# An encoder block on one core: the front in four quarters of the modulation, contraction outermost for head 0, and the x tiles issued from ScalarE's queue

## The chip, the cores and the metric

The kernel runs on one core of a Trainium2 chip. The metric is the device time of one execution in microseconds (us). Before the change it is 2497.02 us, the median of three runs (2496.67, 2497.02, 2499.35). Five engines work beside each other, each through its own list of instructions in order: PE (TensorE, matmuls), DVE (VectorE), ACT (ScalarE), POOL (GpSimd) and SP (SyncE, which here only issues transfers). They wait for each other through counting semaphores. Transfers run on 16 DMA engines that all queues share.

## The reference

An encoder block on x (512 tokens, 2048 features), all in float32, conditioned by a vector c:

```
mod = silu(c) @ w_ada + b_ada            # w_ada: 2048 x 12288, six parts of 2048
sh1, sc1, gt1, sh2, sc2, gt2 = split(mod, 6)
h = rmsnorm(x, g_norm1) * (1 + sc1) + sh1
x = x + gt1 * hybrid_mixer(h)            # proj = h @ w_in; 4 mLSTM heads, both directions
                                         # (q and k through a width-5 convolution and silu),
                                         # windowed attention of 8 heads with rope; then @ w_out
h = rmsnorm(x, g_norm2) * (1 + sc2) + sh2
x = x + gt2 * swiglu(h)                  # w_gate, w_up, w_down, 5632 wide
return rmsnorm(x, g_final)
```

Nothing of the mixer can start before h, and h needs two of the six parts of mod, sh1 and sc1: the product of a vector with a 2048 x 4096 matrix of 33.6 MB.

## The kernel before

**The matrix products.** Each weight matrix is read from HBM in slots of 1 MB (tile wraw, two buffers). ACT copies a slot rounded to float32r (whi), another engine subtracts for the rest (wlo; POOL up to the attention, DVE from there on), and PE forms hi x hi, hi x lo and lo x hi (`mm3`, lines 1376 to 1380). Activations are split the same way (h_hi, h_lo). A matmul has 128x128 weights and 512 columns.

**The modulation.** DVE multiplies each row block of w_ada by its element of silu(c) and adds it to the tile acc (128 x 2048; lines 796 and 799); PE then sums over the partitions. For sh1 and sc1 this goes in two halves of 16 transfers of 1 MB each: half 0 holds the first 1024 columns of both parts, half 1 the others. A half over, PE transposes acc in 16 pieces (line 1422), DVE reduces these (815), adds the bias and the gain (866, 850), and makes eight of the 16 tiles of h: hf in float32 on DVE (857), h_hi on ACT (521), h_lo on DVE (877). The other four parts of mod are accumulated later, in operations spread over the heads (lines 1071, 1074), the attention and the output projection.

**What sets the order.** All of it is written out by hand; there is no scheduler. SP issues the 13 small constants first, then the w_ada transfers with the four x tiles after numbers 0, 3, 8 and 11 (`XLOAD`), through a ring of four buffers; each waits until DVE has used the buffer (`ada_acc`). ACT squares an x tile for its mean square (499), then copies its transposes from PSUM (502), and comes to the next tile only then. DVE takes the mean square of a tile two w_ada operations after the tile's number and normalises it (825) one operation later.

**Head 0.** Its columns of w_in come in slots of 8 row blocks x 256 columns, in the order q, k, v (first half of the contraction), the gates, q, k, v (second half), o twice (`BODY0`). PE does the first three slots with half 0 of h. DVE works out the gates (`gate_rows_`, lines 917 to 964) while PE is still in the second halves; PE transposes the result (`gate_columns`, 1489), DVE runs the convolutions of q and k (`conv`, 1041 and 1044; `silu`, 1054), PE turns v (`turn_v`). Then the loop over heads 1 to 3 begins with the slot of its first weights; in this trace that is the matmul at 242.35 us. From there on the order of the heads is the same in both kernels.

## Time and profile before

| quantity | value |
|---|---|
| median of three runs | 2497.02 us |
| profiled execution, span | 2496.3 us |
| PE busy | 2325.1 us, 93% of the span |
| DVE busy | 1211.0 us, 49% |
| ACT busy | 636.9 us, 26% |
| POOL busy | 297.4 us, 12% |
| bytes read and written | 317 MB |

The page gives the profiled execution by its span, from the first to the last instruction; the median of the runs is 0.7 us above it. PE is busy nearly all the time except in the first tenth: there the busy tenths of the page's second part begin with 1 and 6, and the share of the DMA engines with 8 and 8. A line of the timeline view gives the start, the time, the engine and line, the output and inputs, how many instructions were merged, and in brackets how long the engine was idle before and what released it.

### The profile page before, as it was taken

Reading aid. Unit: us, or ns where it says so; the run is one execution under the profiler, and the core shown is the slowest. Engines: PE = TensorE matmul, PEld = TensorE weight load, DVE = VectorE, ACT = ScalarE, POOL = GpSimd, SP = SyncE. Lnnn points to the kernel's source line nnn. Section 1 sums busy time; section 2 is a strip of 40 time slices with the busy share of each in tenths; the row PEclk is TensorE's granted clock in tenths of the full one; section 3 lists DMA queues with packets and bytes.
Section 4 is the critical chain, followed back from the end, with each engine's and each line's share of the span. In section 5 each row is a group of like instructions: output and inputs, shape, how many; then the busy total and the mean of one; then the engine's idle time right before and its main releaser. Section 6 shows DMA issues by size and latency. Waiting matters only on the chain.

```text
span 2496.3 us, 26411 instructions
## 1 busy us (share of the span) xinstructions
PE 2325.1 (93%) x10515; PEld 1924.3 (77%) x10515; DVE 1211.0 (49%) x1395; ACT 636.9 (26%) x720; POOL 297.4 (12%) x100
## 2 busy tenths in 40 slices
PE   1677999999997899899999999999999999999997
PEld 1556878787886788788888888888888888888876
DVE  6878464656567545743333333334343434343334
ACT  2231323223235421332121212121221222222222
POOL 0221333333431111100000000000000000000003
PEclk9888999999998999999999999999999999999998
DMA  8855434253453255133323332332233223323322
GB/s 341 281 176 185 154 133 168 101 185 116 154 206 115 102 184 214 58 102 101 100 86 100 101 97 88 101 101 92 93 101 101 90 95 101 101 86 99 101 94 92
DMA packets 148211, 317.79 MB, mean 127 GB/s; under 512 B 5296, under 2 KB 52672, under 8 KB 138816
## 3 DMA queue, kind: packets, MB, share of 16 engines
q1 hardware_dynamic: 148160, 317.10, 37.1%
q8 instruction: 34, 0.56, 0.1%
q14 instruction: 17, 0.14, 0.0%
HBM read 312.88 MB, written 4.19 MB: 127 GB/s over the span
## 4 chain that ended last, share of the span: by engine, by line
PE 80%; DVE 12%; DMA 3%; issue 3%; ACT 2%; POOL 1%; DVEq 0%; SPq 0%; ACTq 0%; POOLq 0%
PE ps L1378 25%; PE ps L1379 25%; PE ps L1380 25%; DMA araw<-in_w_ada 3%; DVE acc L799 2%; DVE qk L1044 2%; DVE acc L1074 1%; PE ps L1508 1%; DVE qk L1041 1%; PE ps L1521 1%; PE ps L1519 1%; PE ps L1616 1%; DVE h_lo L877 0%; DVE hf L857 0%; DVE sm L1168 0%
## 5 line engine op out<-in xcount | busy, mean ns | idle before, releaser
L1281 DVE TENSOR_TENSOR wlo<-wraw,whi 128x2048 fp32r<-128x2048 f32 x130 | 298.0, 2292 | 609.1 <-ACT whi L732 609.1
L1378 PE MATMUL ps<-f_hi,whi 128*128 128x512 f32 x1408 | 548.8, 390 | 3.7 <-DVE f_lo L1296 2.6
L1379 PE MATMUL ps<-f_lo,whi 128*128 128x512 f32 x1408 | 548.3, 389 | 0.0
L1380 PE MATMUL ps<-f_hi,wlo 128*128 128x512 f32 x1408 | 548.2, 389 | 0.0
L732 ACT ACTIVATE whi<-wraw 128x2048 fp32r<-128x2048 f32 x130 | 248.9, 1915 | 923.7 <-PE ps L1380 923.7
L1378 PEld LDWEIGHTS ps<-f_hi,whi 128*128 128x128 f32 x1408 | 264.7, 188 | 59.5 <-issue 3.2
L1380 PEld LDWEIGHTS ps<-f_hi,wlo 128*128 128x128 f32 x1408 | 264.7, 188 | 55.0
L1379 PEld LDWEIGHTS ps<-f_lo,whi 128*128 128x128 f32 x1408 | 264.8, 188 | 54.7
L1378 PE MATMUL ps<-h_hi,whi 128*128 128x512 f32 x720 | 288.5, 401 | 19.2 <-DVE h_lo L877 15.7
L1379 PE MATMUL ps<-h_lo,whi 128*128 128x512 f32 x720 | 283.8, 394 | 0.0
L1380 PE MATMUL ps<-h_hi,wlo 128*128 128x512 f32 x720 | 283.5, 394 | 0.0
L1378 PE MATMUL ps<-a_hi,whi 128*128 128x512 f32 x704 | 274.8, 390 | 2.2 <-DVE a_lo L1313 2.2
L1380 PE MATMUL ps<-a_hi,wlo 128*128 128x512 f32 x704 | 274.6, 390 | 0.0
L1379 PE MATMUL ps<-a_lo,whi 128*128 128x512 f32 x704 | 274.5, 390 | 0.0
L437 POOL TENSOR_TENSOR wlo<-wraw,whi 128x2048 fp32r<-128x2048 f32 x45 | 211.0, 4688 | 446.2 <-ACT whi L513 446.2
L1320 DVE SCALAR_TENSOR_TENSOR xT<-ps,mod,xT 128x512 f32<-128x512 f32 x176 | 131.7, 750 | 194.3 <-PE ps L1380 194.3
L475 POOL COPY ssum<-sqt 128x512 f32<-128x512 f32 x2 | 4.4, 2216 | 1479.2 <-ACT sqt L709 1479.2
L1378 PEld LDWEIGHTS ps<-h_hi,whi 128*128 128x128 f32 x720 | 137.7, 191 | 51.4 <-POOL wlo L437 9.4
L513 ACT ACTIVATE whi<-wraw 128x2048 fp32r<-128x2048 f32 x45 | 86.0, 1911 | 336.6 <-PE ps L1380 300.9
L1380 PEld LDWEIGHTS ps<-h_hi,wlo 128*128 128x128 f32 x720 | 137.3, 191 | 29.4
L1379 PEld LDWEIGHTS ps<-h_lo,whi 128*128 128x128 f32 x720 | 137.6, 191 | 27.7
L1378 PEld LDWEIGHTS ps<-a_hi,whi 128*128 128x128 f32 x704 | 132.6, 188 | 30.0 <-DVE a_lo L1313 2.6
(237 smaller groups left out, 2352.0 us busy)
## 6 DMA issues: line engine op xcount, KB each, us to landing
araw<-in_w_ada SPq DMA_DIRECT2D x80, 1024.0 KB, 5.8
wraw<-in_w_in SPq DMA_DIRECT2D x45, 1024.0 KB, 5.3
wraw<-in_w_gate SPq DMA_DIRECT2D x44, 1024.0 KB, 5.2
wraw<-in_w_up SPq DMA_DIRECT2D x44, 1024.0 KB, 5.2
wraw<-in_w_down SPq DMA_DIRECT2D x44, 1024.0 KB, 5.0
wraw<-in_w_out SPq DMA_DIRECT2D x16, 1024.0 KB, 7.3
wraw<-in_w_ada SPq DMA_DIRECT2D x8, 1024.0 KB, 10.2
xst<-in_w_ada SPq DMA_DIRECT2D x8, 1024.0 KB, 6.0
```

Of the source, the lines that this page charges most:

```text
L437: pool.tensor_tensor(wlo[par][:], wraw[par][:], whi[par][:].bitcast(F32), ALU.subtract)\
L513: A(whi[par][:], wraw[par][:], ACT.Copy).then_inc(whi_ok, 1)
L732: A(whi[par][:], wraw[par][:], ACT.Copy).then_inc(vhi_ok, 1)
L799: V_.scalar_tensor_tensor(out=acc[:], in0=slot[:], scalar=csil[:, kt:kt + 1], in1=acc[:], op0=ALU.mult, op1=ALU.add).then_inc(ada_acc, 1)
L1041: ch.link(V_.tensor_scalar(qk[:, t, :], convin[:, t, 0:S], cols[:, bass.ds(tile + C_WC, 1)], cols[:, bass.ds(tile + C_BC, 1)], ALU.mult, A ...
L1044: ins = V_.scalar_tensor_tensor(out=qk[:, t, :], in0=convin[:, t, k:k + S], scalar=cols[:, bass.ds(tile + (C_WC + 16 * k), 1)], in1=qk[:, ...
L1074: V_.scalar_tensor_tensor(out=acc[:], in0=araw[par][:], scalar=csil[:, kt:kt + 1], in1=acc[:], op0=ALU.mult, op1=ALU.add).then_inc(ada_acc, 1)
L1281: V_.tensor_tensor(wlo[k % 2][:], wraw[k % 2][:], whi[k % 2][:].bitcast(F32), ALU.subtract)\
L1320: V_.scalar_tensor_tensor(out=xT[:, t, :], in0=ps[bank + i][:], scalar=mod[:, 5, t:t + 1], in1=xT[:, t, :], op0=ALU.mult, op1=ALU.add).the ...
L1378: pe.matmul(o, w_hi, m_hi, start=first, stop=False)
L1379: pe.matmul(o, w_hi, m_lo, start=False, stop=False)
L1380: return pe.matmul(o, w_lo, m_hi, start=False, stop=last)
```

## The change

- **The modulation goes in quarters.** 512 columns of both parts each; eight pairs of row blocks (1 MB, as two transfers with rows of 2 KB) in place of 16 transfers with rows of 4 KB a half. A pair is two DVE operations of 128 x 1024 on one half of acc (`ada_pair`). PE sums a quarter by eight matmuls with a column of ones (`ada_columns`) in place of 16 transposes, and DVE adds the bias right from PSUM. Then four tiles of h are made, hf now on ACT.
- **Head 0's q, k and v go contraction outermost.** Eight front slots of two row blocks x 768 columns (`front_slot`); six PSUM banks accumulate at a time. The slots of quarter n are issued behind its pairs 4 and 5. Their wlo is made by DVE (`front_lo`) after pairs 6 and 7, not by POOL.
- **The constants and x are issued from ACT's queue**, 13 and then 4 transfers, before ACT's first activation; the x tiles have four buffers of their own. SP starts with w_ada.
- **DVE's order at the start:** mean square n, pair n, normalise n, for n = 0 to 3, then the angles of rope.
- **After the front** PE does the gates and the two o slots; DVE does the convolutions ahead of `gate_rows_`; `gate_columns` and `turn_v` stand behind both. The eight operations of w_ada in head 0 are gone from there: each later part moves up, and 24 in place of 16 operations lie in the attention and the output projection (`LATE_OP`), with one of PE's sums of 16 transposes moved from head 0 to there.

```diff
-        XLOAD = (0, 3, 8, 11)
-        RING0 = [wraw[0], wraw[1], araw[0], araw[1]]
-        RING1 = [xst[0], xst[1], araw[0], araw[1]]
-
-        BODY0 = [(0, 0), (1, 0), (2, 0), None, (0, 1), (1, 1), (2, 1), (3, 0), (3, 1)]
+        RING = [fr0, fr1, araw[0], araw[1]]
+        FRONT = 8
+        FCOLS = 3 * HD
+        FBANK = (0, 1, 2, 3, 6, 7)
+        ADA0 = 64
...
+        LATE_OP = [0, 1, 2, 3, 4, 4, 5, 5, 7, 7, 8, 8, 9, 9, 10, 10, 11, 11, 12, 12, 13, 13, 14, 15]
+        LATE_LD = [0, 1, 2, 3, 4, 4] + [LATE_OP[n - 2] + 2 for n in range(6, 24)]
...
-            def w_slot0(s):
-
-                g, kk = BODY0[s]
-                w_slot(s % 2, s, slice(g * 1024, g * 1024 + 256), kk)
-
+            def front_slot(s):
+
+                if s >= 2:
+                    sp.wait_ge(wlo_ok, s - 1)
+                for k in range(2):
+                    sp.dma_start(wraw[s % 2][:, k * FCOLS:(k + 1) * FCOLS].rearrange("p (g c) -> p g c", g=3),
+                                 w_in[0, s * 256 + k * P:s * 256 + (k + 1) * P, 0:3 * 1024].rearrange(
+                                     "p (g c) -> p g c", g=3)[:, :, 0:HD]).then_inc(w_ld[s % 2], 16)
 
             for n in range(32):
-                ring = RING1 if n >= 16 else RING0
+                quarter, pair = n // 8, n % 8
                 if n >= 4:
-                    sp.wait_ge(ada_acc, n - 3)
-                if n in (16, 17):
-                    sp.wait_ge(xT_ps, 4 * (n - 13))
-                sp.dma_start(ring[n % 4][:].rearrange("p (q c) -> p q c", q=2),
-                             w_ada[0, n % 16 * P:(n % 16 + 1) * P, 0:2 * D].rearrange(
-                                 "p (q h c) -> p q h c", q=2, h=2)[:, :, n // 16, :]).then_inc(ada_ld[n % 4], 16)
-                if n in XLOAD:
-                    tb = XLOAD.index(n)
-                    if tb >= 2:
-                        sp.wait_ge(xT_ps, 4 * (tb - 1))
-                    sp.dma_start(xst[tb % 2][:], x[0, tb * P:(tb + 1) * P, :]).then_inc(x_ld[tb % 2], 16)
...
+                    sp.wait_ge(ada_acc, 2 * (n - 3))
+                for k in range(2):
+                    sp.dma_start(RING[n % 4][:, k * 1024:(k + 1) * 1024].rearrange("p (q c) -> p q c", q=2),
+                                 w_ada[0, pair * 256 + k * P:pair * 256 + (k + 1) * P, 0:2 * D].rearrange(
+                                     "p (q h c) -> p q h c", q=2, h=4)[:, :, quarter, :]).then_inc(ada_ld[n % 4], 16)
+                if pair in (4, 5):
+                    front_slot(2 * quarter + pair - 4)
+            sp.wait_ge(wlo_ok, 7)
+            sp.dma_start(w3(wraw[0], 16), w_in[0, :, COL_G:COL_G + P].rearrange("(k p) c -> p k c", p=P))\
+                .then_inc(w_ld[0], 16)
+            for kk in range(2):
+                w_slot((1 + kk) % 2, 9 + kk, slice(3 * 1024, 3 * 1024 + HD), kk)
...
-                sp.wait_ge(ada_acc, 32 + m - 1)
+                sp.wait_ge(ada_acc, m + (ADA0 - 1))
                 sp.dma_start(araw[par][:], w_ada[0, kt * P:(kt + 1) * P, q]).then_inc(ada_ld[2 + par], 16)
...
+                act.dma_start(dst, src).then_inc(const_ld, 16)
+            for n in range(TB):
+                act.dma_start(xst[n][:], x[0, n * P:(n + 1) * P, :]).then_inc(x_ld[n], 16)
...
             for tb in range(TB):
-                act.wait_ge(x_ld[tb % 2], 16 * (tb // 2 + 1))
+                act.wait_ge(x_ld[tb], 16)
                 if tb:
                     act.wait_ge(ssq_ok, tb)
-                A(junk[:], xst[tb % 2][:], ACT.Square, accum_out=ssq[:, tb:tb + 1]).then_inc(ssq_ok, 1)
+                A(junk[:], xst[tb][:], ACT.Square, accum_out=ssq[:, tb:tb + 1]).then_inc(ssq_ok, 1)
...
+            for quarter in range(4):
+                for s in (2 * quarter, 2 * quarter + 1):
+                    if s >= 2:
+                        act.wait_ge(w_used, 2 * (s - 1))
+                    hi(s, s % 2, 2 * (s // 2 + 1), 2 * FCOLS)
+                act.wait_ge(mod_ok, quarter + 1)
+                for kt in range(4 * quarter, 4 * quarter + 4):
+                    if kt >= 4:
+                        act.wait_ge(hlo_ok, kt - 3)
+                    A(hf[:, kt % 4, :], xnT[:, kt, :], ACT.Identity, scale=mod[:, 1, kt:kt + 1],
+                      bias=mod[:, 0, kt:kt + 1]).then_inc(hf_ok, 1)
                     A(h_hi[:, kt, :], xnT[:, kt, :], ACT.Identity, scale=mod[:, 1, kt:kt + 1],
                       bias=mod[:, 0, kt:kt + 1]).then_inc(hhi_ok, 1)
...
+            def first():
+
+                act.wait_ge(w_used, 14)
+                hi(8, 0, 9)
+                for t in range(4):
+                    evac(convin[:, t, 2:2 + S], FBANK[t], tile_done(0, t // 2, t % 2))
+                for i in range(2):
+                    evac(vT[:, i, :], 6 + i, tile_done(0, 2, i))
+                act.wait_ge(w_used, 16)
+                hi(9, 1, 9)
+                conv_sigmoids(0, 5)
+                conv_sigmoids(0, 6)
+                act.wait_ge(w_used, 18)
+                hi(10, 0, 10)
+                gates()
+                for s in (11, 12):
+                    act.wait_ge(w_used, 2 * (s - 1))
+                    hi(s, s % 2, s // 2 + 5)
+                exp_minus_m()
+                turned_v(0)
...
-            def h_half(half):
-
-                ada_take0(half)
...
+            def ada_pair(n):
+
+                quarter, pair = n // 8, n % 8
+                half = slice(quarter % 2 * 1024, quarter % 2 * 1024 + 1024)
+                dve.wait_ge(ada_ld[n % 4], 32 * (n // 4) + 32)
...
+                    else:
+                        dve.wait_ge(ada_acc, 2 * n + k)
+                        V_.scalar_tensor_tensor(out=acc[:, half], in0=slot, scalar=csil[:, kt:kt + 1],
+                                                in1=acc[:, half], op0=ALU.mult, op1=ALU.add).then_inc(ada_acc, 1)
...
+            def front_lo(s):
+
+                dve.wait_ge(whi_ok, s + 1)
+                V_.tensor_tensor(wlo[s % 2][:, 0:2 * FCOLS], wraw[s % 2][:, 0:2 * FCOLS],
+                                 whi[s % 2][:, 0:2 * FCOLS].bitcast(F32), ALU.subtract).then_inc(wlo_ok, 1)
...
+            def h_quarter(quarter):
+
+                part = slice(4 * quarter, 4 * quarter + 4)
+                dve.wait_ge(ada_sum0, quarter + 1)
...
-                        h_float(kt + 1)
+                    dve.wait_ge(hf_ok, kt + 1)
                     dve.wait_ge(hhi_ok, kt + 1)
-                    V_.tensor_tensor(h_lo[:, kt, :], hf[:, kt % 2, :], h_hi[:, kt, :].bitcast(F32), ALU.subtract)\
+                    V_.tensor_tensor(h_lo[:, kt, :], hf[:, kt % 4, :], h_hi[:, kt, :].bitcast(F32), ALU.subtract)\
                         .then_inc(hlo_ok, 1)
...
+            for n in range(32):
+                quarter, pair = n // 8, n % 8
+                if n < TB:
+                    mean_square(n)
+                ada_pair(n)
+                if n < TB:
+                    normalise(n)
+                if n == 3:
                     trig()
...
-                if n % 16 == 15:
-                    h_half(n // 16)
+                if pair >= 6:
+                    front_lo(2 * quarter + pair - 6)
+                if pair == 7:
+                    h_quarter(quarter)
...
-            body(0, "first")
+            conv_pair(0, 0)
+            gates_in()
+            conv_pair(0, 2)
+            select(0)
+            gate_rows_()
+            gate_columns()
...
-                if v >= 4:
-                    ada_b(v % 2, 48, v, 8 + v % 8, v % 8 == 0, 16 * (8 + 24 + v // 2 + 1))
                 if v == 7:
                     for b in range(4):
-                        ada_take(40 + b, 4 + 6, 4 + b)
+                        ada_take(20 + b, 3 + 6, 4 + b)
+                if v == 11:
+                    for b in range(4):
+                        ada_take(24 + b, 4 + 6, b)
+                for n in range(4, 24):
+                    if LATE_OP[n] == v:
+                        ada_late(n)
...
+            def ada_columns(quarter):
+
+                pe.wait_ge(ada_acc, 16 * (quarter + 1))
+                for j in range(8):
+                    c = quarter % 2 * 1024 + j * P
+                    last = pe.matmul(ps[5][:, 8 * quarter + j:8 * quarter + j + 1], acc[:, c:c + P], ones[:, 0:1],
+                                     start=True, stop=True)
+                last.then_inc(ada_sum0, 1)
...
+            for s in range(FRONT):
+                if s % 2 == 0:
+                    ada_columns(s // 2)
+                pe.wait_ge(wlo_ok, s + 1)
+                for k in range(2):
+                    kt = 2 * s + k
                     pe.wait_ge(hlo_ok, kt + 1)
...
+                    for t in range(6):
+                        c = k * FCOLS + t * P
+                        last = mm3(ps[FBANK[t]][:], whi[s % 2][:, c:c + P], wlo[s % 2][:, c:c + P], h_hi[:, kt, :],
+                                   h_lo[:, kt, :], kt == 0, kt == KT - 1)
+                        if k == 1 and t in (2, 5):
+                            last.then_inc(w_used, 1)
+            pe.wait_ge(wlo_ok, 9)
...
-                if v == 7:
+                if v == 6:
                     pe.wait_ge(c_add, 4)
-                    ada_turn(10, (4, 5, 6, 7))
+                    ada_turn(13, (4, 5, 6, 7))
+                if v == 10:
+                    pe.wait_ge(c_add, 8)
+                    ada_turn(14, (0, 1, 2, 3))
                 if v == 14:
```

Where DVE's order moves at the start, up to the first normalised tiles (acc is the modulation's sum, tiny holds the mean squares, xst the x tiles, fr, wraw and araw the ring). Before:

```order
L786 COPY cols<-ps 128x272
L789 TENSOR_TENSOR csil<-cols,tiny 128x16
L796 TENSOR_SCALAR acc<-wraw_66,csil 128x2048
L799 SCALAR_TENSOR_TENSOR acc<-wraw_67,csil,acc 128x2048
L799 SCALAR_TENSOR_TENSOR acc<-araw_72,csil,acc 128x2048
L820 TENSOR_SCALAR tiny<-tiny 128x1
L830 CAST ang<-posi 128x512
L831 TENSOR_SCALAR ang<-ang,invf 128x512
L799 SCALAR_TENSOR_TENSOR acc<-araw_73,csil,acc 128x2048
L825 TENSOR_SCALAR xst_95<-xst_95,tiny 128x2048
```

And now, the same engine and place:

```order
L798 COPY cols<-ps 128x272
L801 TENSOR_TENSOR csil<-cols,tiny 128x16
L823 TENSOR_SCALAR tiny<-tiny 128x1
L865 TENSOR_SCALAR acc<-fr_95,csil 128x1024
L868 SCALAR_TENSOR_TENSOR acc<-fr_95,csil,acc 128x1024
L828 TENSOR_SCALAR xst_98<-xst_98,tiny 128x2048
L823 TENSOR_SCALAR tiny<-tiny 128x1
L868 SCALAR_TENSOR_TENSOR acc<-fr_96,csil,acc 128x1024 x2
L828 TENSOR_SCALAR xst_99<-xst_99,tiny 128x2048
L823 TENSOR_SCALAR tiny<-tiny 128x1
```

A mean square (tiny) stands ahead of the pair of its own number, where it stood behind two later operations.

DVE at the end of head 0, where the convolutions (qk) stand; acol are the gates' columns read from PSUM. Before, the rows of the gates were done by then:

```order
L968 COPY acol<-ps 128x504
L1074 SCALAR_TENSOR_TENSOR acc<-araw_72,csil,acc 128x2048
L1074 SCALAR_TENSOR_TENSOR acc<-araw_73,csil,acc 128x2048
L1041 TENSOR_SCALAR qk<-convin,cols 128x512
L1044 SCALAR_TENSOR_TENSOR qk<-convin,cols,qk 128x512 x4
L1041 TENSOR_SCALAR qk<-convin,cols 128x512
L1044 SCALAR_TENSOR_TENSOR qk<-convin,cols,qk 128x512 x4
L1054 SCALAR_TENSOR_TENSOR qk<-qk,Pt 128x512 x2
L1083 TENSOR_REDUCE modp<-ps 128x4 x2
```

Now, on the same engine (gsb are the gates, li the first of their rows, both read from PSUM):

```order
L1064 SCALAR_TENSOR_TENSOR qk<-qk,Pt 128x512 x2
L923 TENSOR_SCALAR gsb<-ps,bgate 16x512
L1051 TENSOR_SCALAR qk<-convin,cols 128x512
L1054 SCALAR_TENSOR_TENSOR qk<-convin,cols,qk 128x512 x4
L1051 TENSOR_SCALAR qk<-convin,cols 128x512
L1054 SCALAR_TENSOR_TENSOR qk<-convin,cols,qk 128x512 x4
L1064 SCALAR_TENSOR_TENSOR qk<-qk,Pt 128x512 x2
L985 COPY sel_58<-ident 64x128 x2
L929 COPY li<-ps 32x512
L930 COPY li<-ps 32x512
```

The chain of the gates has moved behind all four convolutions, and the w_ada operations have left.

ACT in head 0 (whi is a slot's high part, convin and vT are read from PSUM, az and acol belong to the gates, Pt holds the sigmoids of the convolutions). Before:

```order
L543 ACTIVATE convin<-ps 128x512 x2
L513 ACTIVATE whi_68<-wraw_66 128x2048
L513 ACTIVATE whi_69<-wraw_67 128x2048
L543 ACTIVATE convin<-ps 128x512 x2
L513 ACTIVATE whi_68<-wraw_66 128x2048
L543 ACTIVATE vT<-ps 128x512 x2
L538 ACT_TABLE_LOAD
L538 ACTIVATE acol<-acol 128x144
L620 ACT_TABLE_LOAD
L620 ACTIVATE Pt<-qk 128x512 x2
```

Now:

```order
L509 ACTIVATE whi_68<-wraw_66 128x2048
L539 ACTIVATE convin<-ps 128x512 x4
L539 ACTIVATE vT<-ps 128x512 x2
L509 ACTIVATE whi_69<-wraw_67 128x2048
L580 ACT_TABLE_LOAD
L580 ACTIVATE Pt<-qk 128x512 x4
L509 ACTIVATE whi_68<-wraw_66 128x2048
L528 ACTIVATE az<-az 64x512
L530 ACT_TABLE_LOAD
L530 ACTIVATE az<-az 64x512
```

All four sigmoids now stand ahead of the high part of slot 10, the second o slot.

## Rows read from the trace of the kernel before

**Rows 1.** Windows view: stretch, its us, busy us and instructions by engine, PEclk, DMA share, GB/s.

```profile
0.00:158.06 158.06, 69.96 (x287) 54.99 (x288) 127.57 (x110) 42.72 (x51) 27.16 (x21) 0.85 0.84 301
158.06:242.35 84.29, 69.04 (x301) 56.25 (x300) 64.61 (x86) 20.23 (x20) 23.26 (x5) 0.89 0.41 137
860.00:1010.00 150.00, 148.73 (x698) 124.16 (x697) 75.09 (x53) 31.18 (x24) 20.36 (x10) 1.00 0.55 199
```

**Rows 2.** Chain of waits, window 0 to 260: start, us, what.

```profile
41.33 8.44 DMA araw<-in_w_ada
```

**Rows 3.** Timeline of DVE in the front.

```profile
23.18 0.15 DVE L820 TENSOR_SCALAR tiny<-tiny 128x1 f32<-128x1 f32 x1
...
26.48 1.28 DVE L825 TENSOR_SCALAR xst<-xst,tiny 128x2048 f32<-128x2048 f32 x1
...
28.59 2.15 DVE L838 SCALAR_TENSOR_TENSOR ang<-kf,ang 128x512 f32<-128x512 f32 x3
...
42.42 2.34 DVE L799 SCALAR_TENSOR_TENSOR acc<-araw,csil,acc 128x2048 f32<-128x2048 f32 x1
44.86 2.35 DVE L799 SCALAR_TENSOR_TENSOR acc<-wraw,csil,acc 128x2048 f32<-128x2048 f32 x1
```

**Rows 4.** Timeline of ACT in the front.

```profile
32.18 1.90 ACT L499 ACTIVATE junk<-xst 128x2048 f32<-128x2048 f32 x1
33.98 0.19 ACT L499 ACTIVATION_READ_ACCUMULATOR junk<-xst 128x1 f32 x1
...
75.56 5.73 ACT L521 ACTIVATE h_hi<-xnT,mod 128x512 fp32r<-128x512 f32 x8
```

**Rows 5.** Timeline of SP's queue: the first issue of an x tile.

```profile
6.95 0.47 SPq L330 DMA_DIRECT2D xst<-in_x  x1
```

**Rows 6.** DMA view: packets, MB, share of 16 engines; windows 1300:1500, then 300:420.

```profile
q1 hardware_dynamic: 10013, 19.89, 30.4%
...
q1 hardware_dynamic: 9476, 16.80, 39.9%
```

**Rows 7.** The page's groups: wlo on DVE; busy us, mean ns, idle before.

```profile
L1281 DVE TENSOR_TENSOR wlo<-wraw,whi 128x2048 fp32r<-128x2048 f32 x130 | 298.0, 2292 | 609.1 <-ACT whi L732 609.1
```

**Rows 8.** Windows view: PE at its slow and at its full clock.

```profile
80.94:86.20 5.26, 5.25 (x12) 3.77 (x12) 5.23 (x4) 2.16 (x2) 3.02 (x1) 0.50 0.68 219
100.00:120.00 20.00, 20.00 (x90) 16.55 (x89) 19.38 (x7) 2.69 (x2) 4.68 (x1) 1.00 0.89 293
```

**Rows 9.** Timeline of PE: sum of a half, gate columns, first slot of head 1.

```profile
140.32 3.93 PE L1422 MATMUL ps<-ident,acc 128*128 128x128 f32 x16 [17.25 <-DVE acc L799]
...
201.00 4.48 PE L1489 MATMUL ps<-ident,arow 64*128 64x36 f32 x20 [7.08 <-DVE arow L964]
205.29 1.90 PE L1489 MATMUL ps<-ident,az 64*128 64x36 f32 x8
...
242.35 0.79 PE L1378 MATMUL ps<-h_hi,whi 128*128 128x512 f32 x1 [2.57 <-POOL wlo L437]
```

**Rows 10.** Timeline of DVE from the last tile of h to the convolutions.

```profile
156.77 1.29 DVE L877 TENSOR_TENSOR h_lo<-hf,h_hi 128x512 fp32r<-128x512 f32 x2
...
166.53 0.68 DVE L919 COPY li<-ps 32x512 f32<-32x512 f32 x1 [6.28 <-PE ps L1483]
...
176.04 4.71 DVE L938 TENSOR_TENSOR_SCAN mx<-aa,blm 64x128 f32<-64x128 f32 x1
...
180.97 0.48 DVE L938 TENSOR_TENSOR_SCAN mx<-aa,blm 64x128 f32<-64x128 f32 x1
...
200.80 0.14 DVE L964 COPY arow<-arow 1x1 f32<-1x1 f32 x1
...
228.44 3.11 DVE L1044 SCALAR_TENSOR_TENSOR qk<-convin,cols,qk 128x512 f32<-128x512 f32 x4
...
235.08 1.47 DVE L1054 SCALAR_TENSOR_TENSOR qk<-qk,Pt 128x512 f32<-128x512 f32 x2
```

**Rows 11.** Timeline of POOL: the low part of a slot.

```profile
175.53 4.93 POOL L437 TENSOR_TENSOR wlo<-wraw,whi 128x2048 fp32r<-128x2048 f32 x1 [9.75 <-ACT whi L513]
```

355 lines of the change are left out of this document (130 added, 225 removed).

## The prediction

> **What bounds the kernel now.** The first view is the one by windows [rows 1]. In the output projection PE is busy 148.7 of 150 us: what the change adds there counts only as PE's own work. In the front, up to the end of the last h_lo at 158.06 [rows 10], PE is busy 70 of 158 us, DVE 128, and the DMA engines 84% of the time; from there to the first slot of head 1 at 242.35 [rows 9] PE is busy 69 of 84. The chain of waits [rows 2] shows what binds the front: DVE's additions into acc, and between them waits for the next w_ada transfer, of 8.4 us for instance. So the front is near the limit of DMA and not far from DVE's. Every later stage begins where it ends, and the order of the heads stays. I therefore work out one number, the time at which head 1's first slot starts, and compare it with 242.35.
>
> **Start to the first normalise.** Before, x tile 0 was issued at 6.95 behind the constants [rows 5]. 13 issues of about 0.45 us on ACT give the same 6.9. But SP has by then queued four pairs, 4.2 MB, from 0.75 on. Rows of 2 KB run at 19.89 MB in 30.4% of 200 us = 327 GB/s [rows 6], so a pair takes 3.2 us, the four 12.8 (until about 15). If the queues share the engines equally, 1 MB of x lands at about 15; if x is last, at 18. I take 16, with both ends kept. ACT squares it in 2.1 us [rows 4]: DVE's mean square at 18.2.
> The Trainium skill, "DMA: Bandwidth & Descriptors" (Issuing engines are not separate DMA queues), says that transfers from different issuing engines interleave on the same 16 DMA engines and that a second queue saves only issue time. No run so far has two queues; by this rule alone x would land at 15, and the sum below would be 1 us less.
>
> **The x tiles, a new wait on DVE.** ACT squares tile n+1 only after it has copied the transposes of tile n, which need DVE's normalise of n. Before, that normalise ended at 27.76 [rows 3] and the next square at 34.17 [rows 4]: 6.4 us. DVE did w_ada operations meanwhile, since its mean square stood later. Now the mean square stands ahead of the pair, and DVE, which is in order, waits 6.4 us three times, with pairs and transfers queued behind it.
> A pair: 2048 elements take 2.35 us [rows 3], 512 take 3.11/4 = 0.75 with their gap [rows 10], so 1024 take 1.29, an estimate on the line between them (half of 2.35, 1.18, is the other end). With gaps of 0.10 and 0.03 a pair takes 2.7 us, the first of a quarter 2.1, since its first operation has one input (half of 1.28, [rows 3]).
> A round is 0.2 + 2.7 + 1.3 + 6.4 = 10.6 us. The first normalise ends at 18.2 + 0.2 + 2.1 + 1.3 = 21.8, the fourth at 21.8 + 3 x 10.6 = 53.6.
>
> **Rest of quarter 0.** The angles 7.5 us (2.15 for three chained operations, [rows 3], twice, and seven short ones near 0.45), pairs 4 to 7 10.8, two front_lo of 1536 columns 1.75 each (0.75 x 2.29, [rows 7], and a start), 2.2 for whi of slot 0, which ACT reaches only after the sines: 24 us, so 77.6.
>
> **The four tiles of h.** PE sums after an idle stretch, so at the slow clock: 16 passes took 3.93 us [rows 9], twice the time at the full clock; front_lo hides 1.75, and 0.3 to 2.3 remain: I take 1.5. Bias and gain 0.45. hf is now on ACT beside h_hi, 0.72 each [rows 4], so a tile comes every 1.43 us while DVE's h_lo takes 0.69 [rows 10]: DVE waits for ACT. 4 x 1.43 + 0.7 + 0.3 of handshakes. Sum 8.7, of which DVE works 3. Quarter 0 ends at 86.3.
>
> **Quarters 1 to 3.** 2.1 + 7 x 2.7 = 21.0; front_lo 3.5; h 8.7; and a wait on DMA. Pair n+4 is issued when pair n is used up. From then until pair 14 has landed three pairs and two front slots must pass (0.79 MB each, 2.2 us at the 351 GB/s of [rows 6] for rows of 1 KB and 8 KB mixed): 14.0 us and 1.9 of latency, against four to five pairs of DVE's work. That leaves 2.7 us, between none and 4. Sum 35.9 each; the last h_lo ends at 86.3 + 3 x 35.9 = **194**, 36 us later than before.
> What the change gains is inside this sum: no hf on DVE, no POOL operation beside DVE in the front, PE's slots in DVE's shadow. The DMA wait shrinks, since DVE is the later one nearly everywhere.
>
> **From the last tile to head 1.** The quarter's first h_lo ends 4.3 us before the last, at 189.7. PE then has two slots, 72 matmuls. At the full clock 20.0/90 = 0.22 us each, at the granted 0.50 twice that; twelve ran slow after an idle stretch [rows 8]. 12 x 0.44 + 60 x 0.225 = 18.8: PE's front ends at T = 208.5. Counted from T: evacuation, whi of slot 9 and POOL's wlo of slot 9 (4.5 to 4.9, [rows 11]) end at 8.2. The second convolution stands in that stretch. A DVE operation with two inputs that starts while POOL works ends after it, as the 4.71 us for 0.48 of a scan show, begun inside POOL's 175.53 to 180.46 [rows 10, 11]. So convolutions 0 and 1 (3.6 each) and their silu (1.47, [rows 10]) end at 12, the gates are read by 13, convolutions 2 and 3 with silu end at 22. ACT does the four sigmoids ahead of whi of slot 10, whose wlo is therefore late too, but PE has the first o slot meanwhile.
> The rows of the gates took 200.9 - 166.5 = 34.4 us [rows 10], in it three such stops behind POOL of 4.2 to 4.3: 21.6 of its own. Now wlo of slots 10, 11 and 12 fall into it, 2.5 + 4 + 4.5 = 11 us. They end at T + 54.6. Gate columns 6.3 [rows 9], the copy 0.7, turn_v 1.0, handshakes 0.3: head 1 starts at T + 63, **271.5**, against 242.35: **+29 us**. Before, the gates ran in the shadow of PE's second halves; now they stand behind all of the front and the convolutions, and PE waits for them.
>
> **Later stages.** 16 transposes more in the output projection, 2.0 us at the full clock (half of [rows 9]), where PE is the bound. Eight transfers more raise the DMA share there from 55% to about 70%: hidden, but in the worst case a slot comes late, up to 6 us in all. I take 2. Sum: span 2496.3 + 29 + 2 = 2527.3, with the 0.7 between span and median **2528 us**.
>
> **Rivals.** (a) *A late start and a crowded projection*: ACT's issues take twice SP's 0.45 us (+7), or x comes last (+2), and the projection loses its 6: 2537 to 2548. For: two queues at once are new. Against: the bytes ahead of x are bounded by four pairs. (b) *A cheaper front*: pairs at twice 1.18 without gaps (-9), no DMA wait (-8), or POOL outside the gates' chain (-7 to -11): 2504 to 2519. For: 1024 columns are nowhere in the trace. Against: the sum uses the gaps that it shows. (c) *Faster after all*: DMA binds, as before, and not DVE. 32 pairs x 3.2 + x 10.4 + front slots 17.9 = 131 us; pair 31 lands at 133, and with two front_lo, the last pairs and h the last tile is done by 148. The tail of 77.5 then ends at 225, and the time is 2528 - 46 = 2482. The point from which it decides: a last h_lo before 163 makes the kernel faster. DVE would have to lose over 30 us of the sum; the waits for squares (19) and for ACT's tiles (23) are 42, but program order holds both. (d) *No change*: 29 us lost in the front and won back to within 5; nothing in the profile pays that.
>
> **Chances.** The forecast, 2519 to 2537: 0.62. (a) 0.14, (b) 0.16, (c) 0.05, (d) 0.03. A measurement can tell 0.2%, 5 us, from no change. Slower is the forecast, (a) and (b): 0.92; same 0.03; faster 0.05. The range takes in the forecast and the nearer half of (a) and of (b): 2512 to 2543, leaving out about 0.2.
>
> **What will show it.** DVE idle before the mean squares at the start, three times near 6.4 us, released by ACT; h_lo paced by ACT near 1.43 us; the last h_lo near 194; PE idle over 10 us before the gate columns; the first slot of head 1 near 271; later stages as long as before to 3 us. The forecast is wrong if the last h_lo ends before 163, if DVE does not wait for the squares, or if the stage of the heads changes its length.

## The result: 2524.4 us, and the profile after

The changed kernel takes 2524.44 us (median of four runs, 2523.63 to 2525.78) against 2496.85 us (four runs): 1.0108 times as long, with an interval of 1.0093 to 1.0123. The profiled execution spans 2521.9 us, against 2496.3 before.

The windows view of the changed kernel, cut at the end of its last h_lo (191.98) and at the first slot of head 1 (269.75); the third row is a stretch of the output projection, as the third of [rows 1] (columns as there):

```profile
0.00:191.98 191.98, 89.78 (x357) 74.23 (x358) 118.13 (x124) 56.64 (x70) 7.52 (x16) 0.85 0.70 243
191.98:269.75 77.77, 59.53 (x249) 48.22 (x247) 51.87 (x90) 20.36 (x21) 23.46 (x5) 0.85 0.28 95
885.60:1035.60 150.00, 150.00 (x713) 125.61 (x712) 96.76 (x65) 31.19 (x24) 20.46 (x10) 1.00 0.69 253
```

The front ends 33.9 us later than before, and the tail behind it is 6.5 us shorter (77.8 in place of 84.3). Head 1 starts 27.4 us later, the span is 25.6 us longer. So all of the loss lies in the front, and there neither DVE (busy 118 of 192 us) nor the DMA engines (0.70) are full; before, they were at 128 of 158 us and 0.84 [rows 1].

What DVE waits for, in its timeline (start, time, line, output and inputs; in brackets how long it was idle before and what released it). First the mean squares and normalisations of x, the counterpart of [rows 3]:

```profile
20.05 0.15 DVE L823 TENSOR_SCALAR tiny<-tiny 128x1 f32<-128x1 f32 x1 [3.60 <-ACT junk L495]
...
29.83 0.15 DVE L823 TENSOR_SCALAR tiny<-tiny 128x1 f32<-128x1 f32 x1 [6.45 <-ACT junk L495]
...
40.09 0.15 DVE L823 TENSOR_SCALAR tiny<-tiny 128x1 f32<-128x1 f32 x1 [6.38 <-ACT junk L495]
...
52.96 1.28 DVE L828 TENSOR_SCALAR xst<-xst,tiny 128x2048 f32<-128x2048 f32 x1
...
78.18 0.23 DVE L882 TENSOR_TENSOR mod<-ps,cols 128x4 f32<-128x4 f32 x2 [2.00 <-PE ps L1433]
...
80.26 0.69 DVE L890 TENSOR_TENSOR h_lo<-hf,h_hi 128x512 fp32r<-128x512 f32 x1 [1.66 <-ACT h_hi L522]
81.67 0.69 DVE L890 TENSOR_TENSOR h_lo<-hf,h_hi 128x512 fp32r<-128x512 f32 x1 [0.72 <-ACT h_hi L522]
```

Two of the three waits of 6.4 us for ScalarE's squares (the third stands before the tile of 52.96); then, in the last three rows, the end of quarter 0: 2.00 us for PE's sums, 1.66 for the first tile from ACT, 0.72 for each further one. The same pattern comes in the other quarters, with a wait for w_ada in the middle:

```profile
102.59 2.61 DVE L868 SCALAR_TENSOR_TENSOR acc<-araw,csil,acc 128x1024 f32<-128x1024 f32 x2 [1.86 <-DMA araw<-in_w_ada]
...
191.29 0.69 DVE L890 TENSOR_TENSOR h_lo<-hf,h_hi 128x512 fp32r<-128x512 f32 x1 [0.72 <-ACT h_hi L522]
```

The tail, the counterpart of [rows 9 to 11], in the timeline of DVE:

```profile
210.46 7.33 DVE L1054 SCALAR_TENSOR_TENSOR qk<-convin,cols,qk 128x512 f32<-128x512 f32 x4
...
228.62 0.67 DVE L929 COPY li<-ps 32x512 f32<-32x512 f32 x1
...
231.48 3.18 DVE L931 SCALAR_TENSOR_TENSOR az<-zz 64x512 f32<-64x512 f32 x1
...
238.09 5.99 DVE L944 TENSOR_TENSOR_SCAN bb<-ones,zz 64x128 f32<-64x128 f32 x4
...
249.24 4.87 DVE L956 TENSOR_TENSOR az<-bb,mx 32x512 f32<-32x512 f32 x1
...
260.96 0.14 DVE L974 COPY arow<-arow 1x1 f32<-1x1 f32 x1
```

The low parts of slots 9 to 12 in the timeline of POOL, same stretch:

```profile
210.58 5.09 POOL L417 TENSOR_TENSOR wlo<-wraw,whi 128x2048 fp32r<-128x2048 f32 x1 [4.96 <-ACT whi L509]
229.59 4.53 POOL L417 TENSOR_TENSOR wlo<-wraw,whi 128x2048 fp32r<-128x2048 f32 x1 [13.93 <-ACT whi L509]
239.15 4.65 POOL L417 TENSOR_TENSOR wlo<-wraw,whi 128x2048 fp32r<-128x2048 f32 x1 [5.03 <-ACT whi L509]
248.97 4.60 POOL L417 TENSOR_TENSOR wlo<-wraw,whi 128x2048 fp32r<-128x2048 f32 x1 [5.17 <-ACT whi L509]
```

The gate columns and the first slot of head 1 in the timeline of PE:

```profile
261.16 4.48 PE L1479 MATMUL ps<-ident,arow 64*128 64x36 f32 x20 [14.22 <-DVE arow L974]
...
269.75 0.78 PE L1393 MATMUL ps<-h_hi,whi 128*128 128x512 f32 x1
```

Each long row on DVE (7.33 for four additions that take 3.11 elsewhere, 3.18 for one operation, 5.99 for four scans, 4.87 for one sum) holds an operation that began under a POOL row and lasts until 0.3 to 0.6 us after that row's end; in the first it is the second addition, which the chain of waits has from 211.24 for 4.99 us. PE stands idle for 14.22 us before the gate columns; behind these and the transposes of v head 1 begins.

### The profile page after: what moved, and what is told of

Its sections match the earlier page's. It is cut to its first block, busy times and chain, and to the rows that moved or that the text cites. A ratio compares the mean times of both kernels' runs of the same rounds, so it can differ in the third digit from the quotient of the medians.

```text
span 2521.9 us, 26554 instructions
## 1 busy us (share of the span) xinstructions
PE 2337.3 (93%) x10547; PEld 1937.3 (77%) x10547; DVE 1196.8 (47%) x1409; ACT 655.9 (26%) x743; POOL 273.2 (11%) x94
## 4 chain that ended last, share of the span: by engine, by line
PE 80%; DVE 11%; issue 3%; ACT 3%; DMA 2%; POOL 0%; ACTq 0%; DVEq 0%; SPq 0%; POOLq 0%
PE ps L1393 24%; PE ps L1394 24%; PE ps L1395 24%; DVE acc L868 2%; DVE qk L1054 2%; DMA araw<-in_w_ada 1%; PE ps L1498 1%; DVE acc L1084 1%; DVE qk L1051 1%; PE ps L1511 1%; PE ps L1509 1%; PE ps L1433 1%; PE ps L1610 1%; PE ps L1421 1%; PE ps L1411 0%
## 5 line engine op out<-in xcount | busy, mean ns | idle before, releaser
L744 ACT ACTIVATE whi<-wraw 128x2048 fp32r<-128x2048 f32 x130 | 248.9, 1915 | 923.7 <-PE ps L1395 923.7
L417 POOL TENSOR_TENSOR wlo<-wraw,whi 128x2048 fp32r<-128x2048 f32 x39 | 183.9, 4716 | 508.9 <-ACT whi L509 508.9
L509 ACT ACTIVATE whi<-wraw 128x2048 fp32r<-128x2048 f32 (+1 forms) x47 | 86.3, 1838 | 292.9 <-PE ps L1395 248.6
```

Of the source, the lines that this page charges most:

```text
L417: pool.tensor_tensor(wlo[par][:], wraw[par][:], whi[par][:].bitcast(F32), ALU.subtract)\
L509: A(whi[par][:, 0:width], wraw[par][:, 0:width], ACT.Copy).then_inc(whi_ok, 1)
L744: A(whi[par][:], wraw[par][:], ACT.Copy).then_inc(vhi_ok, 1)
```

## The experiments

Each e kernel is the changed kernel with one thing altered; the c kernels put several together. "Last h_lo" is the end of its row on DVE, "head 1" the start of its first slot on PE, both from the profiled execution. e4 and e5 leave the front as it is in the changed kernel and have 193.08 and 192.63 there in place of 191.98, so a difference of about 1 us in one of these columns says nothing.

| kernel | median, us | ratio to the kernel before | last h_lo | head 1 |
|---|---|---|---|---|
| before | 2496.9 | 1 | 158.06 | 242.35 |
| changed | 2524.4 | 1.0093 to 1.0123 | 191.98 | 269.75 |
| e1, squares first | 2505.8 | 1.0019 to 1.0048 | 172.66 | 249.54 |
| e2, constants and x from SP | 2519.4 | 1.0070 to 1.0104 | 186.23 | 263.23 |
| e3, h between pairs | 2498.9 | 0.9998 to 1.0017 | 165.22 | 241.81 |
| e4, low parts on DVE | 2517.8 | 1.0066 to 1.0100 | 193.08 | 263.27 |
| e5, gates before a convolution | 2521.1 | 1.0076 to 1.0110 | 192.63 | 265.69 |
| e6, front low parts on POOL | 2530.7 | 1.0115 to 1.0151 | 199.19 | 275.86 |
| c1, e1 and e3 | 2479.1 | 0.9911 to 0.9944 | 147.02 | 224.71 |
| c2, and e4 and e5 | 2466.0 | 0.9857 to 0.9890 | 147.35 | 212.11 |
| c3, and e2 | 2468.7 | 0.9871 to 0.9904 | 148.09 | 212.90 |
| c4, c2 with x scaled on ACT | 2467.8 | 0.9866 to 0.9902 | 146.92 | 212.75 |

**e1: ScalarE squares all four tiles before it copies transposes.** The prediction's largest single term is that DVE, in order, waits behind ACT's order.

```diff
                 A(junk[:], xst[tb][:], ACT.Square, accum_out=ssq[:, tb:tb + 1]).then_inc(ssq_ok, 1)
+            for tb in range(TB):
                 for q in range(4):
                     act.wait_ge(xT_ps, 4 * tb + q + 1)
```

> Only ScalarE's order changes: all four squares of x stand ahead of the first copy of transposes. Theory (the front is lost in waits that the order on DVE and ACT makes): DVE's three idle stretches of 6.4 us before the mean squares go, the fourth normalise ends near 36 in place of 54.2, the last h_lo near 174 in place of 192, head 1 begins 18 us earlier, time about 2506. Rival (the w_ada transfers are the limit just behind): the 18 us come back as waits for w_ada inside the quarters, the last h_lo stays after 183, time 2516 or more.

Measured: 2505.76 us; the last h_lo at 172.66, 19.3 us earlier. The timeline of DVE in this kernel:

```profile
24.07 0.15 DVE L824 TENSOR_SCALAR tiny<-tiny 128x1 f32<-128x1 f32 x1
...
34.19 1.28 DVE L829 TENSOR_SCALAR xst<-xst,tiny 128x2048 f32<-128x2048 f32 x1
```

The second to fourth mean square have no idle time in front of them (the row at 24.07 is the second), and the fourth normalisation ends at 35.5 in place of 54.2. The 19 us are worth 18.7 at the end. The rival, that transfers would take it back, is out.

**e2: the constants and the x tiles from SP's queue again.** x tile n stands ahead of pair n.

```diff
             for n in range(32):
                 quarter, pair = n // 8, n % 8
+                if n < TB:
+                    sp.dma_start(xst[n][:], x[0, n * P:(n + 1) * P, :]).then_inc(x_ld[n], 16)
...
-                act.dma_start(dst, src).then_inc(const_ld, 16)
-            for n in range(TB):
-                act.dma_start(xst[n][:], x[0, n * P:(n + 1) * P, :]).then_inc(x_ld[n], 16)
```

> The constants and the x tiles go back to SyncE's queue: 13 constants, then x tile n ahead of pair n for n = 0 to 3. Theory (x behind four queued pairs is what makes the start late, the second queue is no gain): x tile 0 lands near 13 in place of 17.9, the first mean square near 15, all later things about 4 us earlier, time about 2520; the three waits of 6.4 us stay. Rival (the second queue is a gain, since w_ada starts 6 us sooner): w_ada comes 6 us later and everything with it, time about 2530.

Measured: 2519.42 us, the last h_lo 5.8 us earlier. The first square of x in this kernel's timeline of ACT:

```profile
12.80 1.91 ACT L494 ACTIVATE junk<-xst 128x2048 f32<-128x2048 f32 x1 [1.67 <-DMA xst<-in_x]
```

The same in the changed kernel:

```profile
17.93 1.91 ACT L495 ACTIVATE junk<-xst 128x2048 f32<-128x2048 f32 x1 [1.70 <-DMA xst<-in_x]
```

x tile 0 is there 5.1 us earlier, although w_ada starts 6 us later; 1.0 of the 5.1 is its issue, at 6.46 here and at 7.45 in the changed kernel. The three waits for squares stay (6.1 to 6.3). So the second queue, with w_ada from the first microsecond on, gave nothing here and cost 5 us. The kernel changes the queue and the order against w_ada together, so which of the two it is, it does not tell.

**e3: a quarter's h between the next quarter's pairs on DVE.**

```diff
                 ada_pair(n)
+                if quarter and pair == 0:
+                    h_mod(quarter - 1)
+                if quarter and pair in (1, 2):
+                    h_tiles(4 * quarter + 2 * pair - 6, 4 * quarter + 2 * pair - 4)
...
-                if pair == 7:
-                    h_quarter(quarter)
+            h_mod(3)
+            h_tiles(12, 16)
```

Here `h_mod` is the first half of `h_quarter` (bias and gain) and `h_tiles` its loop over tiles.

> DVE's order alone: a quarter's bias, gain and four h_lo stand between the first three pairs of the next quarter and not ahead of them (the last quarter stays). Theory (DVE waits there for PE's sums and for ACT's tiles, 2.0 + 1.7 + 3 x 0.7 = 5.8 us a quarter, with transfers ready): quarters 1 to 3 take about 30.5 us in place of 35.6, the last h_lo near 177, time about 2509. Rival (transfers bind): the waits for w_ada, 1.9 to 5.1 us a quarter now, grow by what h gives back, the last h_lo stays after 187, time 2520 or more.

Measured: 2498.92 us, 25.5 us less, where the theory had 15 and the rival under 5. The windows view of quarters 1 and 2, each from its first pair to the first pair of the next:

```profile
76.55:103.70 27.15, 21.80 (x93) 18.20 (x93) 25.89 (x26) 8.72 (x10) 0.00 (x0) 0.81 1.02 362
103.70:130.90 27.20, 21.38 (x91) 17.66 (x91) 25.75 (x26) 8.73 (x10) 0.00 (x0) 0.81 1.03 369
```

The same two quarters in the windows view of the changed kernel, each from one quarter's last h_lo to the next one's:

```profile
85.18:120.05 34.87, 21.61 (x88) 17.95 (x87) 26.36 (x27) 8.72 (x10) 0.00 (x0) 0.73 0.80 286
120.05:156.31 36.26, 22.88 (x91) 18.93 (x90) 26.36 (x26) 8.72 (x10) 0.00 (x0) 0.74 0.78 275
```

A quarter takes 27.2 us in place of 34.9 and 36.3. The 5.8 us of waits for PE and ACT are gone, and so are nearly all of the waits for w_ada (at most 0.9 us left in a quarter). Both kernels move the same bytes. The DMA engines were at 0.80 because SP could not issue while DVE waited, not because they were slow: at the end of quarter 1 SP issues nothing from 110.28 to 122.07, and from 116 to 122 us the share of the engines is 0.00. At 1.02 they move 362 to 369 GB/s, where the prediction had 351. The expectation's 30.5 us took only about the visible waits for PE and ACT away and left those for w_ada.

**e4: the low parts of slots 8 to 12 on DVE and not on POOL.**

```diff
-            pool.wait_ge(wlo_ok, FRONT)
-            for s in range(8, 13):
-                lo(s, s % 2)
+            pool.wait_ge(wlo_ok, 13)
...
+            tail_lo(8)
             conv_pair(0, 0)
+            tail_lo(9)
             gates_in()
             conv_pair(0, 2)
             select(0)
+            tail_lo(10)
             gate_rows_()
+            tail_lo(12)
             gate_columns()
...
                 ch.link(V_.tensor_tensor(aa[:], li[:], bb[:], ALU.subtract))
+                tail_lo(11)
```

> The low parts of slots 8 to 12 move from POOL to DVE, 2.3 us each, at places where DVE waits or behind the convolutions. Theory (DVE's operations with two inputs stand still while POOL works, in four stops of 4.2, 2.5, 4.1 and 4.2 us): the convolutions take 3.1 us for four operations each, the rows of the gates 24 us with one low part among them in place of 32.5, head 1 begins 6 to 7 us earlier than 269.75, time about 2518. Rival (the long operations have another cause): they stay long, three low parts of 2.3 us come on top, head 1 begins up to 7 us later, time about 2531.

Measured: 2517.78 us; from the last h_lo to head 1 70.2 us in place of 77.8. The timeline of DVE, the rows that were 7.33, 3.18 and 5.99 long:

```profile
210.58 3.12 DVE L1059 SCALAR_TENSOR_TENSOR qk<-convin,cols,qk 128x512 f32<-128x512 f32 x4
...
233.71 0.68 DVE L935 SCALAR_TENSOR_TENSOR az<-zz 64x512 f32<-64x512 f32 x1
...
237.83 1.77 DVE L948 TENSOR_TENSOR_SCAN bb<-ones,zz 64x128 f32<-64x128 f32 x4
```

They take 3.12, 0.68 and 1.77, and the rows of the gates 23.8 us (230.85 to 254.63) with a low part of 2.29 at 240.35 inside, where they took 32.5. POOL has no row in this stretch any more. The stops are POOL's.

**e5: the rows of the gates ahead of k's second convolution.**

```diff
             gates_in()
-            conv_pair(0, 2)
+            conv(0, 2)
             select(0)
             gate_rows_()
+            conv(0, 3)
             gate_columns()
+            silu(0, 2)
+            silu(0, 3)
```

ACT's sigmoid 3 moves behind slot 12's high part.

> Order in the tail alone: DVE's convolution 3 and the two silu of k stand behind the rows of the gates, ACT's sigmoid 2 stays ahead of the high part of slot 10, sigmoid 3 comes behind that of slot 12; POOL keeps the low parts. Theory (the rows of the gates set the end, and they wait for DVE and not for PE): the rows start 3 us earlier, when PE's selection is done near 225.3 in place of 228.6; head 1 3 us earlier, near 266.5, time about 2521. Rival (POOL's stops move with the order and take it back, or k's convolution comes too late for the first scores): no change, 2524.

Measured: 2521.14 us, head 1 at 265.69, 4.1 us earlier. The rows of the gates begin at 224.67 in place of 228.62 and take as long as before, 32.4 us: all three stops still fall into them (a single operation of 2.99 us, four scans of 6.00), the last now on the smallest operation there is. The timeline of DVE:

```profile
242.61 0.15 DVE L954 TENSOR_TENSOR blm<-bb,mx 64x1 f32<-64x1 f32 x1
...
243.31 4.43 DVE L954 TENSOR_TENSOR blm<-bb,mx 64x1 f32<-64x1 f32 x1
```

And of POOL, the low part of slot 12:

```profile
243.23 4.49 POOL L417 TENSOR_TENSOR wlo<-wraw,whi 128x2048 fp32r<-128x2048 f32 x1 [3.55 <-ACT whi L509]
```

A sum of one column takes 0.15 us at 242.61 and 4.43 at 243.31, begun 0.08 us after POOL's row; it ends when that does.

**e6: the low parts of the front back on POOL.** This undoes one part of the change.

```diff
-                if pair >= 6:
-                    front_lo(2 * quarter + pair - 6)
...
+            for s in range(FRONT):
+                pool.wait_ge(whi_ok, s + 1)
+                pool.tensor_tensor(wlo[s % 2][:, 0:2 * FCOLS], wraw[s % 2][:, 0:2 * FCOLS],
+                                   whi[s % 2][:, 0:2 * FCOLS].bitcast(F32), ALU.subtract).then_inc(wlo_ok, 1)
```

> The low parts of the eight front slots go from DVE back to POOL, as it was before the change; all else is the changed kernel. DVE saves 2 x 1.75 us a quarter. A low part of 1536 columns takes POOL about 3.5 us (three quarters of 4.6). Theory (DVE's operations with two inputs stand still under POOL): in each quarter DVE's additions into acc lie in those 7 us and lose 3 to 4 us where DVE does not wait for w_ada anyway; nothing is gained, the last h_lo stays within 5 us of 192, time 2519 to 2529. Rival (POOL works beside DVE at no cost): 3.5 us a quarter, the last h_lo near 178, time about 2510.

Measured: 2530.66 us, the last h_lo 7.2 us later; the theory's 5 were not enough. Quarter 1 in the timeline of DVE:

```profile
96.37 11.37 DVE L871 SCALAR_TENSOR_TENSOR acc<-fr,csil,acc 128x1024 f32<-128x1024 f32 x4
107.84 5.32 DVE L871 SCALAR_TENSOR_TENSOR acc<-araw,csil,acc 128x1024 f32<-128x1024 f32 x4
116.82 0.23 DVE L885 TENSOR_TENSOR mod<-ps,cols 128x4 f32<-128x4 f32 x2 [3.66 <-PE ps L1434]
```

The two low parts of the quarter in the timeline of POOL:

```profile
98.03 4.27 POOL L430 TENSOR_TENSOR wlo<-wraw,whi 128x1536 fp32r<-128x1536 f32 x1 [19.26 <-ACT whi L512]
103.24 3.42 POOL L430 TENSOR_TENSOR wlo<-wraw,whi 128x1536 fp32r<-128x1536 f32 x1 [0.94 <-ACT whi L512]
```

Four additions take 11.37 us in place of 5.32: 6.05 lost for 2 x 1.75 saved. And the wait for PE's sums is 3.66 in place of 2.00, since no low part of DVE lies beside them any more. This part of the change, the low parts on DVE, was a gain.

**c1: e1 and e3 together.**

> The two changes of order in the front together: all squares first on ACT, h between the pairs of the next quarter on DVE. Theory (two separate waits in one in-order stream): the gains of 19 and 27 us add, the last h_lo near 146, head 1 near 223, time about 2478, below the kernel before. Rival (transfers bind; the DMA engines were busy all of quarters 1 and 2 when h stood between the pairs): the 19 us are partly given back as waits for w_ada, last h_lo after 155, time 2487 or more.

Measured: 2479.09 us. The gains of 19.3 and 26.8 us at the last h_lo add up to 45.0 of 46.1. This is the changed kernel with two changes of order, and it is faster than the kernel before by 0.6 to 0.9%.

**c2: the tail too.** To c1 come the low parts of e4 and the order of e5, with `tail_lo(10)` behind `conv(0, 2)` and ACT's sigmoid 2 behind the high part of slot 10.

> The front of the kernel above, and the tail with the low parts of slots 8 to 12 on DVE and the rows of the gates ahead of convolution 3. Theory: the tail is 6.5 us shorter by the low parts and some 5 more by the order, since the rows now start when PE's selection is done; head 1 near 211.5, time about 2466. Rival (with the low parts on DVE the order gains nothing, DVE's own work is the limit): 2472.

Measured: 2465.96 us, 1.1 to 1.4% below the kernel before and the lowest median of all. From the last h_lo to head 1 64.8 us: of 77.8, e4 took 7.6 and e5 4.7, and both together 13.0.

**c3: c2 with constants and x from SP's queue.**

> The kernel above with the constants and the x tiles in SyncE's queue again, x tile n ahead of pair n. Theory (an early x is worth more than an early w_ada): another 5 to 6 us, time about 2461. Rival (now that DVE waits no more, the 6 us by which w_ada starts later count): no gain or a loss, 2466 to 2472, with new waits for w_ada in the front.

Measured: 2468.65 us, no gain. The start in the timeline of DVE:

```profile
14.92 0.15 DVE L824 TENSOR_SCALAR tiny<-tiny 128x1 f32<-128x1 f32 x1 [3.60 <-ACT junk L492]
...
20.31 0.15 DVE L824 TENSOR_SCALAR tiny<-tiny 128x1 f32<-128x1 f32 x1 [1.29 <-ACT junk L492]
21.19 2.61 DVE L869 SCALAR_TENSOR_TENSOR acc<-fr,csil,acc 128x1024 f32<-128x1024 f32 x2 [0.72 <-DMA fr<-in_w_ada]
...
34.19 1.28 DVE L829 TENSOR_SCALAR xst<-xst,tiny 128x2048 f32<-128x2048 f32 x1
```

The last normalisation in the timeline of DVE of c2:

```profile
34.03 1.28 DVE L830 TENSOR_SCALAR xst<-xst,tiny 128x2048 f32<-128x2048 f32 x1
```

The first mean square is at 14.92 in place of 20.66 in c2. DVE starts 5.7 us earlier, and then waits at each tile for x (up to 1.29, released by its square) and for its pair (up to 0.72): they arrive in turn, one of each, 2 MB, every 5.2 to 5.5 us. The fourth normalisation is 0.2 us later than in c2. What paid 5 us while DVE waited for squares pays nothing once it does not.

**c4: c2 with the four normalisations on ACT.** `x_scaled(tb)` writes x times its factor with an ACT copy, and `normalise` leaves DVE.

> The best kernel so far (order of the front, low parts on DVE, gates ahead) with the four normalisations of x, 1.28 us each, on ScalarE in place of DVE. Theory (DVE's own work still sets the first quarter, where it is busy 37.6 of 40 us and the DMA engines 85%): quarter 0 ends 4 to 5 us earlier and what follows too, time about 2461. Rival (the transfers are the limit now, they are busy all the time in quarters 1 and 2): the 5 us come back as waits for w_ada, 2465 or more.

Measured: 2467.76 us, no gain, as the rival said, but not by the rival's way alone. The first low part on DVE:

```profile
51.53 1.76 DVE L883 TENSOR_TENSOR wlo<-wraw,whi 128x1536 fp32r<-128x1536 f32 x1 [2.47 <-ACT whi L515]
```

In c2 it begins at 51.30. ACT, now with four scalings more ahead of its copies, comes to the sines and to the first high part later, and DVE waits 2.47 us for it; in the next two quarters waits for w_ada of 0.8 and 1.6 us remain. A third resource stood right behind the first two.

## Why the prediction was right

2528 was forecast and 2524.4 measured, in the forecast's own range; the steps follow in its order.

- **Start.** x tile 0 was put at 16, between 15 and 18; its square begins at 17.93 and the first mean square at 20.05, not 18.2. The choice between the ends was wrong by 1.9 us; ACT's 13 issues took 0.51 us each and not 0.45, which is 0.5 of it. The prediction's 15 was worked out from the Trainium skill ("DMA: Bandwidth & Descriptors", Issuing engines are not separate DMA queues), which says that transfers of different issuing engines interleave; the equal shares of the bytes were the prediction's own reading, and the trace does not bear them out. What that section says of a second queue, that only issue time is saved, agrees with e2: w_ada starts 6 us later there, and the kernel is 5 us faster.
- **Pairs.** 1.29 us for an operation of 1024 columns was estimated from its neighbours; the trace has 1.28 to 1.30.
- **The new wait on DVE.** 3 x 6.4 us forecast; 6.45, 6.38 and 6.38 measured, released by ACT's squares. The fourth normalisation was to end at 53.6 and ends at 54.24. e1 shows the cause, not only the wait.
- **Quarters.** 86.3 forecast for quarter 0, 85.2 measured. That is closer than its parts, by luck: it began 1.6 us late (first normalisation at 23.4, not 21.8), each round was 0.3 shorter (10.3), and the rest up to the sums took 21.9 and not 24, mainly since DVE waited 0.92 for the first high part and not 2.2. Then 35.9 each against 34.9, 36.3 and 35.7. Inside, the four tiles come 1.41 us apart (1.43 forecast), PE's sums cost 2.0 (1.5), the waits for w_ada 1.9, 3.3 and 2.8 (2.7). The last h_lo was put at 194 and ends at 191.98.
- **Tail.** Slots end at about T = 207.1, when ACT gets the last convolution input (208.5 forecast). From T the rows of the gates end after 54.0 us (54.6), head 1 starts after 62.6 (63). POOL's stops inside the rows were put at 11 us; they are 2.5 + 4.2 + 4.2 = 10.9. One reading in it was too narrow: of the three stops that the prediction counts in the rows before, two fall on copies with one input, not two. The first in the timeline of DVE of the kernel before, under POOL's row from 185.07 to 189.82:

```profile
185.40 4.51 DVE L959 COPY arow<-aa 32x128 f32<-32x128 f32 x1
```

  The same copy takes 0.22 elsewhere. The sum counted it all the same, so nothing changed in it.
- **Later stages, the term that was wrong.** I added 2 us for 16 transposes on a PE that I took for full; they cost next to nothing. The windows view of the kernel before, first the opening of head 1 up to its first scores, then the projection from its first to its last transpose of xs:

```profile
242.35:257.74 15.39, 15.39 (x53) 11.31 (x53) 9.37 (x16) 5.75 (x6) 4.59 (x1) 0.84 0.39 138
896.79:1003.32 106.53, 105.26 (x497) 87.93 (x496) 56.24 (x42) 21.84 (x17) 16.54 (x8) 1.00 0.55 198
```

The same two stretches after the change:

```profile
269.75:283.76 14.01, 14.01 (x54) 10.35 (x53) 0.00 (x0) 2.79 (x4) 0.00 (x0) 0.92 0.00 0
921.78:1028.57 106.79, 106.79 (x513) 89.60 (x512) 72.86 (x52) 21.85 (x17) 16.28 (x8) 1.00 0.72 266
```

In the second row of each, PE had 1.27 us of idle time before (106.53 less 105.26); after, with 16 instructions more, it has none, and the stretch is 0.26 us longer. The 1.27 us are one wait, and it was missing from the 148.73 of 150 us in [rows 1] too. The timeline of PE before:

```profile
923.49 0.50 PE L1378 MATMUL ps<-o_hi,whi 128*128 128x512 f32 x1 [1.27 <-DVE modp L806]
```

PE waits here for DVE to reduce the 16 pieces of acc that it has just transposed (from 920.32). The change puts that sum one slot earlier (the diff has `v == 6` in place of `v == 7`), so that a whole slot of matmuls lies between it and its use, and places the second sum likewise; the wait is gone. So the new transposes did not fill a gap: they cost 1.5 us of PE, and an order that the change altered beside them gave 1.3 back. No run tries the two apart.

From head 1 to the end the profiled executions took 2253.95 us before and 2252.15 after, but these 1.8 us are not a gain of the change: the ten other kernels, with the same code on PE from head 1 on, took 2252.19 to 2254.39. The opening of head 1 shows it best. The changed kernel has 14.01 us at a granted clock of 0.92; e1, in which PE comes to it from the same gate columns and v, has

```profile
249.54:264.60 15.06, 15.06 (x55) 11.07 (x53) 0.00 (x0) 2.79 (x4) 0.00 (x0) 0.85 0.00 0
```

and e2 to e6 have 14.95 to 15.05 at 0.85 and 0.86, c1 13.97 at 0.93. Each clock is a mean over matmuls that begin at the slow one of the two levels (1.2 GHz) and end at the full one (2.4 GHz). What made the turn come earlier in some of them stays open. The share of the DMA engines in the projection rose to 0.69, as forecast, and delayed nothing.
- **Span and median.** The sum was made for the span, 2527.3, and 0.7 added. That 0.7 set the span of one execution against the median of others: the record gives each run's time 1.7 to 2.4 us above its own span, before and after. So the profiled execution before was about 1 us longer than the median one, and the one after 0.7 us shorter. The span of 2521.9 is 5.4 below the forecast, the median 3.6; by the medians the kernel lost 27.6 us, and in the profiles head 1 starts 27.4 us later: nearly all of it.
- **The rivals.** (a) asked for a late x and a slower projection: x came at its late end, worth 2 us, but ACT's issues added 0.5 and not 7, and the projection lost nothing. (b) asked for a cheaper front or tail: the pairs do have their gaps, the waits for w_ada are there, and POOL's stops fall into the rows of the gates. (d), no change, is out with 27.6 us. (c) named its point of decision, a last h_lo before 163, and was out with 191.98. But its total held: it put the last tile at 148 and the time at 2482 for a DVE without the waits; c1, which takes most of them away by order alone, has 147.02 and 2479.1. Its terms did not hold one by one (it had 327 GB/s for w_ada, e3 has 362 to 369 in the middle quarters), so the closeness is in part luck. Program order was what stood between the two, as the text said.

What the experiments add: the rebuilt front is not slower in itself. With ACT's squares ahead and h between the pairs (c1) its last h_lo ends 11 us earlier than before the change, and with the tail, which was already 6.5 us shorter, the kernel is 18 us faster. In the changed kernel that gain was spent on waits of one in-order engine.

## What to carry to other kernels

Where an in-order engine both consumes transfers and follows a handshake with other engines, a wait in the handshake can also stop the issue of the transfers behind it. Here the wait showed up twice, and putting ready work between request and answer got back more (e3, 26.8 us) than the visible waits of its three quarters (3 x 5.8). When one resource is relieved, price the next one before counting the gain: e2 was worth 5 us alone and nothing in c3. An engine that looks full over a long window can still hold one wait that a change of order removes: look at what the missing microsecond waits for before pricing new work there. And before a difference of one or two microseconds in a stage is explained, compare the same stage in other kernels that share its code.
